# Sums of the fast feed-forward products made in pairs, and each product computed right behind its gate

## What was changed

In the first feed-forward all four groups of activation sums are made ahead of the first gate operation, two groups at a time (`two_t_tiles`); before, the third and fourth stood between the parts of the first two pairs. In the second, two groups are made after the second pair and two after the third; before, one stood in each of the pairs 2 to 5. ScalarE's order follows. In the loop, the multiplication into `a_raw` (`fast_up`) now comes directly behind the two multiplications that finish silu (`fast_mid`, which is merged into it), and in the second pair of a turn `sums_low` moves behind it.

```diff
@@ -1848,16 +1848,16 @@
                 t_tile(1)
                 root("n_ffn", T)
                 feed_after(u + 1)
+                t_tile(2)
                 feed_after(u + 2)
+                t_tile(3)
                 sigmoids()
                 gate()
-                t_tile(2)
                 feed_after(u + 3)
                 gate()
-                t_tile(3)
                 feed_after(u + 4)
+                feed_after(u + 5)
                 gate()
-                feed_after(u + 5)
                 feed_after(u + 6)
                 sums_hi(0, 0)
                 feed_after(u + 7)
@@ -2092,12 +2092,20 @@
                 feed_after(u + 5)
                 gate()
                 feed_after(u + 6)
-                for k in range(4):
-                    t_tile(k)
-                    gate()
-                    if k < 3:
-                        feed_after(u + 7 + 2 * k)
-                        feed_after(u + 8 + 2 * k)
+                feed_after(u + 7)
+                t_tile(0)
+                t_tile(1)
+                feed_after(u + 8)
+                gate()
+                feed_after(u + 9)
+                t_tile(2)
+                feed_after(u + 10)
+                t_tile(3)
+                gate()
+                feed_after(u + 11)
+                gate()
+                feed_after(u + 12)
+                gate()
                 sums_hi(0, 0)
                 feed_after(u + 13)
                 gate()
@@ -2571,6 +2579,13 @@
                     step(dve.tensor_tensor(t_lo[:, k], t_raw[k % 2][:, :, :], t_hi[:, k].bitcast(F32), ALU.subtract))
                     dve.sem_inc(named("raw_lo"), 1)
 
+                def two_t_tiles(k):
+
+                    t_sums(k)
+                    t_sums(k + 1)
+                    t_low(k)
+                    t_low(k + 1)
+
                 def weight_sums(i, pair):
 
                     c = u + 2 * pair
@@ -2615,17 +2630,13 @@
                     step(dve.tensor_tensor(late_two[:, L], ps[:, x, H], late_two[:, L], ALU.add))
                     dve.sem_inc(bank_free[x], 1)
 
-                def fast_mid():
+                def fast_up(k):
 
                     made.use()
                     dve.wait_ge(*of_fast(name, "e", made.value()))
                     x = ps[:, E_BANK, :]
                     step(dve.tensor_tensor(x, x, tmp[1][:, :], ALU.mult))
                     step(dve.tensor_tensor(x, x, rs[:, :], ALU.mult))
-
-                def fast_up(k):
-
-                    x = ps[:, E_BANK, :]
                     step(dve.tensor_tensor(a_raw[:, bass.ds(k, 1)], x.unsqueeze(1), late_two[:, :].unsqueeze(1), ALU.mult))
                     dve.sem_inc(named("fast_a"), 1)
 
@@ -2645,47 +2656,37 @@
                     sums_low(i, 1)
                     late_up()
                     fast_gate(i, 0)
-                    fast_mid()
                     fast_up(i * R + k)
                     late_sums(i, 1)
                     late_up()
                     fast_gate(i, 1)
                     if not last:
                         weight_sums(i, 3)
-                    fast_mid()
+                    fast_up(i * R + (k + 1))
                     if not last:
                         sums_low(i, 3)
-                    fast_up(i * R + (k + 1))
                     plain_gate(i * (2 * R) + (u + 4), ffn2_banks(2)[0])
                     plain_mid()
 
                 if name == "ffn1":
-                    t_sums(0)
-                    t_sums(1)
-                    t_low(0)
-                    t_low(1)
+                    two_t_tiles(0)
+                    two_t_tiles(2)
                     dve.wait_ge(*of_norm("n_" + gain, "rs", 1))
                     plain_gate(f, ffn_banks(0)[0])
-                    t_sums(2)
                     plain_mid()
                     plain_up(f + 1, ffn_banks(0)[1], 0)
-                    t_low(2)
-                    plain_gate(f + 2, ffn_banks(1)[0])
-                    t_sums(3)
-                    plain_mid()
-                    plain_up(f + 3, ffn_banks(1)[1], 1)
-                    t_low(3)
+                    pair(1, ffn_banks(1))
                     pair(2, ffn_banks(0))
                 else:
                     dve.wait_ge(*of_norm("n_" + gain, "rs", 1))
                     pair(0, ffn2_banks(0))
                     pair(1, ffn2_banks(1))
-                    for j, banks in enumerate((ffn2_banks(2), ffn2_banks(0), ffn2_banks(1), ffn2_banks(0))):
-                        t_sums(j)
-                        plain_gate(f + 4 + 2 * j, banks[0])
-                        t_low(j)
-                        plain_mid()
-                        plain_up(f + 5 + 2 * j, banks[1], 2 + j)
+                    two_t_tiles(0)
+                    pair(2, ffn2_banks(2))
+                    two_t_tiles(2)
+                    pair(3, ffn2_banks(0))
+                    pair(4, ffn2_banks(1))
+                    pair(5, ffn2_banks(0))
                 weight_sums(0, 0)
                 sums_low(0, 0)
                 plain_gate(u - 2, ffn2_banks(2)[0])
```

## The program it belongs to

```python
def rms_norm(x, g):
    y = xf * lax.rsqrt(jnp.mean(xf * xf, axis=-1, keepdims=True) + NORM_EPS)
    return (y * g).astype(x.dtype)

def first_block(x, ...):
    ...
    h = h + merged @ w_out[l]
    u = rms_norm(h, norm_ffn_g[l])
    g, up = jnp.split(u @ w_gate_up[l], 2, axis=-1)
    h = h + (jax.nn.silu(g) * up) @ w_down[l]
    return rms_norm(h, norm_final_g)

def second_block(x, mem, ...):
    ...
    h = rmsnorm(x, g_ffn_pre[l])
    gu = h @ w_ffn_in[l]
    f = (jax.nn.silu(gu[..., :D_FF_2]) * gu[..., D_FF_2:]) @ w_ffn_out[l]
    x = x + rmsnorm(f, g_ffn_post[l])
    return x
```

## The kernel as it stood

| | before |
|---|---|
| time, median of 3 | 1695.36 us (1695.3 to 1696.07) |
| time of the profiled execution | 1696.07 us |
| its span | 1694.3 us |
| TensorE (PE) busy | 1678.3 us (99%) |
| VectorE (DVE) busy | 1008.3 us (60%) |
| ScalarE (ACT) busy | 729.8 us (43%) |
| GpSimd (POOL) busy | 683.2 us (40%) |
| chain that ended last | PE 90%, DVE 6%, ACT 2% |

### Its profile

One profiled execution on the slowest core, in us unless ns is written; L12 is line 12 of the kernel. 1 busy time (PEld: TensorE's weight loads), 2 busy tenths in 40 slices (PEclk: granted clock), 3 DMA queues, 4 the chain that ended last, 5 costly groups with the idle time before them and its releaser, 6 DMA issues.

```text
span 1694.3 us, 25833 instructions
## 1 busy us (share of the span) xinstructions
PE 1678.3 (99%) x8877; PEld 1382.8 (82%) x8877; DVE 1008.3 (60%) x1652; ACT 729.8 (43%) x1187; POOL 683.2 (40%) x308
## 2 busy tenths in 40 slices
PE   9999999999999999999999999999999999999998
PEld 7888777788799998888788766678888988999887
DVE  6654885566867777317497676642233787767513
ACT  7333544444333335327424576552223533334322
POOL 2444322344454554445343101544444344454443
PEclk9999999999999999999999999999999999999999
DMA  5345311222233233334322111123332232333331
GB/s 202 109 153 156 106 62 52 65 88 93 91 106 100 93 123 112 100 99 132 133 87 88 49 40 50 51 66 97 99 99 88 86 102 88 99 106 105 100 98 64
DMA packets 47642, 162.36 MB, mean 96 GB/s; under 512 B 5724, under 2 KB 7900, under 8 KB 47304
## 3 DMA queue, kind: packets, MB, share of 16 engines
q1 hardware_dynamic: 43440, 150.70, 28.3%
q10 hardware_dynamic: 4120, 10.59, 1.9%
HBM read 156.91 MB, written 4.76 MB: 95 GB/s over the span
## 4 chain that ended last, share of the span: by engine, by line
PE 90%; DVE 6%; ACT 2%; issue 1%; DMA 0%; DVEq 0%; ACTq 0%; SPq 0%
PE ps L584 21%; PE ps L585 21%; PE ps L586 21%; PE ps L702 4%; PE ps L703 4%; PE ps L704 4%; PE ps L839 2%; PE ps L821 2%; PE ps L1272 1%; PE ps L1271 1%; PE ps L1273 1%; PE ps L865 1%; DVE t_lo L2571 1%; PE ps L1169 1%; DVE tmp L2150 1%
## 5 line engine op out<-in xcount | busy, mean ns | idle before, releaser
L500 POOL TENSOR_TENSOR w_lo<-w_raw,w_hi 128x1024 fp32r<-128x1024 f32 x260 | 643.9, 2483 | 886.5 <-ACT w_hi L1354 859.4
L1354 ACT ACTIVATE w_hi<-w_raw 128x1024 fp32r<-128x1024 f32 x271 | 284.0, 1054 | 324.7 <-PE ps L586 218.0
L584 PE MATMUL ps<-u_hi,w_hi 128*128 128x512 f32 x984 | 402.8, 409 | 1.5 <-POOL w_lo L500 1.3
L586 PE MATMUL ps<-u_hi,w_lo 128*128 128x512 f32 x984 | 384.1, 390 | 0.0
L585 PE MATMUL ps<-u_lo,w_hi 128*128 128x512 f32 x984 | 383.9, 390 | 0.0
L584 PEld LDWEIGHTS ps<-u_hi,w_hi 128*128 128x128 f32 x984 | 185.0, 188 | 46.9 <-issue 8.6
L586 PEld LDWEIGHTS ps<-u_hi,w_lo 128*128 128x128 f32 x984 | 184.7, 188 | 39.8
L585 PEld LDWEIGHTS ps<-u_lo,w_hi 128*128 128x128 f32 x984 | 185.2, 188 | 36.8 <-issue 1.4
L584 PE MATMUL ps<-a_hi,w_hi 128*128 (+1 forms) x264 | 102.9, 390 | 0.0
L586 PE MATMUL ps<-a_hi,w_lo 128*128 (+1 forms) x264 | 102.7, 389 | 0.0
L585 PE MATMUL ps<-a_lo,w_hi 128*128 (+1 forms) x264 | 102.7, 389 | 0.0
(11 more groups left out here) (457 smaller groups left out, 3595.0 us busy)
## 6 DMA issues: line engine op xcount, KB each, us to landing
w_raw<-stream SPq DMA_DIRECT2D x277, 512.0 KB, 3.5
g_rep<-g_one ACTq DMA_DIRECT2D x1, 2560.0 KB, 13.4
spread<-m_rows ACTq DMA_DIRECT2D x4, 512.0 KB, 4.2
tmp<-tmp ACTq DMA_DIRECT2D x32, 64.0 KB, 2.8
bias<-g_rep ACTq DMA_DIRECT2D x1, 2048.0 KB, 10.6
outT<-hT SPq DMA_DIRECT2D x13, 128.0 KB, 1.8
hT<-xT SPq DMA_DIRECT2D x3, 512.0 KB, 7.7
mem_in<-memT ACTq DMA_DIRECT2D x1, 1024.0 KB, 7.2
```

Source lines behind the costliest of these rows:

```text
L500: pool.tensor_tensor(w_lo[:, slot], w_raw[:, slot], w_hi[:, slot].bitcast(F32), ALU.subtract)\
L584: pe.matmul(out, wh, xh, start=start, stop=False)
L586: return pe.matmul(out, wl, xh, start=False, stop=stop)
L1354: act.activation(w_hi[:, slot], w_raw[:, slot], ACT.Copy).then_inc(hi_ready, 1)
```

## Timing with the edit

| | before | after |
|---|---|---|
| time, median | 1695.56 us (1695.3 to 1696.07) | 1725.23 us (1723.42 to 1725.71) |
| span of the profiled execution | 1694.3 us | 1723.6 us |
| TensorE busy | 1678.3 us | 1685.5 us |
| mean granted clock | 1.0 | 0.995 |

The account below looks back on a forecast made before the run. TensorE was taken to set the time, busy 1678.3 of 1694.3 us. Bank waits of +10.5 us less gains of 8.5 us gave +2, so 1697.4 us, no clear change; range 1689.5 to 1702.5 us.

Parts of the forecast that it names:

- Computing the product right behind the middle part: In the loop, it should save a gap of about 0.2 us in each of nine turns, some 2 us.
- An operation wholly in SBUF that meets GpSimd's subtraction sits it out: On VectorE in the preparation, such an operation takes 2.25 us where the same form takes 0.35 to 0.38.
- TensorE was to wait for banks: Later gate operations free banks late: 2 to 8 us, likeliest 7, in the second feed-forward; likeliest 3.5 in the first.
- the likeliest case: In the second feed-forward's preparation, TensorE stands for 7 us; 26 us of VectorE work was given for three collisions.
- The estimate of the fourth gate operation: Second feed-forward: from 1362.35, about 19 us without collisions, 26 with three, so it ends at 1384 to 1390.
- The waits at the first turn of each loop (5.6 us) and for GpSimd (about 1.2 us): TensorE's waits near the change, for VectorE at loop entry and GpSimd's low parts, which an earlier preparation can win.
- the prediction's 10.5 us of bank waits: Loss in both feed-forwards: likeliest 7 us in the second and 3.5 us in the first.
- its 6.8 us of gains: Gains from the earlier preparation: about 5.6 us of loop entry and 1.2 us of GpSimd.
- The strongest way to the other side: GpSimd's subtractions miss most groups of activation sums; bank waits shrink to 2 us in all, time about 1689 us; faster 0.24.
- The slowest case given: Both feed-forwards' bank waits are at their longest, time near 1702 us; slower 0.35.

## Looking back

### Why the prediction was wrong

The main cause of the 29.7 us is a collision in the loop. VectorE's subtraction that makes the low part of the weight sums (`sums_low`) used to begin 0.9 us ahead of a subtraction of GpSimd; moved behind the product (the multiplication into `a_raw`) it begins 0.05 us behind it, and lasts 3.95 instead of 1.76 us. VectorE had no slack there: with the low part 0.26, 0.84 and 2.19 us longer, the turn took 31.51, 32.10 and 33.47 us instead of 31.26 us, so in the changed kernel each of nine turns grew by 2.2 us. With the loop's order changed alone the kernel took 1715.9 us against 1695.87 us before, 20.0 us more. With the low part cut to 2.60 us by an earlier GpSimd start it took 1703.49 us, and with GpSimd's operation cut to 0.46 us, which leaves work out, 1692.81 us (part of that gain lies ahead of the turns). The activation sums made earlier cost most of the rest: with them alone the kernel took 1704.42 us, 8.6 us more.

Point by point:

- **Computing the product right behind the middle part (the two multiplications that finish silu) was to save a gap of about 0.2 us per turn, 2 us in all: this step failed.** It cost 20 us, and the gap was not saved either: with a collision at the same place, turns in the old and in the new order both took 33.36 us. The sum looked only at gaps between VectorE's instructions and put the delay of the low part at nothing. Before, TensorE's matmuls waited for VectorE only in the first turn of each loop, but its weight loads did so in seven later turns, 0.2 us or less each: VectorE was just in time. That the low part lies wholly in SBUF, that GpSimd's operation began 0.9 us behind it in each of the nine turns, and that the product moved ahead of it takes 0.9 us with its gap, all stood in the trace of before; the prediction used this very mechanism, but only for the preparation.
- **An operation wholly in SBUF that meets GpSimd's subtraction sits it out: right.** In the changed kernel's loop and its preparation alike, operations that met a running subtraction of GpSimd ended only after it. The Trainium skill, page "SBUF — State Buffer", section "Who interferes with whom", says that a VectorE instruction with two SBUF inputs contends with a GpSimd instruction that reads SBUF, and that "Issue order, not op shape, decides who blocks". The trace agrees both ways: before, with VectorE 0.9 us ahead, GpSimd's operation was the one stretched, to 3.12 us; with GpSimd 1.4 us ahead VectorE's was, to 2.60 us, and after the change, with GpSimd 0.05 us ahead, to 3.95 us.
- **TensorE was to wait for banks, likeliest 7 us in the second feed-forward and 3.5 us in the first: right in kind**, 8.59 and 3.56 us. The 8.59 us lie just above the 2 to 8 us given: four operations of the second preparation met GpSimd, where the likeliest case had three. The estimate of the fourth gate operation, which frees the bank, does not close by itself: 19 and 26 us from 1362.35 us of the span, where the first sum began before, and its own 0.69 us give an end near 1382 and 1389, not 1384 and 1390. Measured from the first sum to that operation's start, it was 27.9 us.
- **The waits at the first turn of each loop (5.6 us) and for GpSimd (about 1.2 us) were to go: right.** With the changed preparation alone none of them is listed.
- **The clock behind a bank wait was left out.** After 3.56 us and after 8.59 us without matmuls the granted clock was 0.50, and 14 and 13 matmuls each took 0.2 us longer, 5.5 us in all. With the changed preparation (the activation sums ahead of the loop) alone it was 14 and 7 matmuls, 4.3 us, and the kernel took 8.6 us more than before, where the prediction's 10.5 us of bank waits less its 6.8 us of gains give 3.7 us. The waits themselves, 12.1 instead of 10.5 us, make up 1.6 us of the difference.
- **The strongest way to the other side**, GpSimd's subtractions missing most of the groups of activation sums, saw GpSimd's timing as what could decide, but only within the preparation; there they met four operations in the second feed-forward. The slowest case given, 1702 us, is near the 1704.42 us of the preparation alone, but had longer bank waits in place of the lower clock, so the nearness is luck. No case had the loop's 20 us.

That the new order is longer by itself is ruled out: with the sigmoid put ahead of the weight copy on ScalarE, which puts a collision of 2.1 us at another operation of the turn (one of the weight sums), the old order took 1714.81 us and the new one 1714.55 us.

### What to carry to other kernels

Before an operation with all its data in SBUF is moved on VectorE, even by less than a microsecond, look up which GpSimd operation runs beside it and which of the two starts first; here 0.9 us of delay turned GpSimd's wait into VectorE's, 2.2 us in every turn. A move that takes such a collision away at one place has to be followed through the whole turn, since a swap on ScalarE carried it to another operation at the same price. A preparation made earlier also delays whatever frees a bank behind it, and a wait of TensorE of some microseconds costs more than its length when the clock falls.

### What the runs showed of the hardware

After each of the two bank waits (3.56 and 8.59 us without matmuls) TensorE ran at the lower level, granted clock 0.50, 1.2 GHz, with matmuls 0.43 us apart instead of 0.23 us, for 6.0 and 5.6 us in the changed kernel. With the changed preparation alone, after waits of the same lengths, it was 6.0 and 3.1 us. The Trainium skill, page "TensorE: Matmul & The Clock Gate", Part 1, says that "the default state is throttled, and activity releases the throttle"; the trace agrees, as the level was low after each pause and rose while matmuls ran without a break. The nine waits of up to 1.7 us in the loop did not lower it: with the loop's order alone the mean granted clock was 1.0.
